# Weights packed unit by unit into rows of 4 KB, and a shorter ring of rounded weights in the second block

## The chip, the cores and the metric

The kernel runs on the 8 cores of one Trainium2 chip, two dies of four cores, as eight independent programs: nothing is exchanged between cores. Each core has a matrix engine (TensorE, PE in the profile), a vector engine (VectorE, DVE), a scalar engine (ScalarE, ACT), GpSimd (POOL) and SyncE (SP), which here issues every transfer from the main memory (HBM) to the on-chip memory (SBUF) on one queue that feeds 16 DMA engines. The metric is the device time in microseconds of the slowest core. The kernel before takes 757.59 us (median of three runs, 755.57 to 758.62).

## The reference, cut to what matters

The model is two transformer-like blocks over a sequence of 512 tokens with 1024 features, all in float32.

```python
# first block, twice (l = 0, 1)
h = rmsnorm(x, norm_g[l]);  z = h @ w_in[l]
o_gla = gla_mix(...) * silu(g_gate)                  # chunked gated linear attention
q = rmsnorm(c_q) @ w_uq[l];  kv = rmsnorm(c_kv) @ w_ukv[l]
o_mla = block_causal_attention(q, k, v) * silu(m_gate)
x = x + concat([o_gla, o_mla]) @ w_out[l]

# second block, once
proj = rmsnorm(x, g_mix) @ w_in_2                    # q, k, v | u, v of the gating unit | gates
merged = gates0 * (y_attn @ w_branch_attn) + gates1 * (y_sgu @ w_branch_sgu)
h = x + merged @ w_out_2
h = h + memory_cross_attention(rmsnorm(h), rmsnorm(mem), w_q_cross, w_kv_cross, w_o_cross)
gt, up = split(rmsnorm(h, g_ffn) @ w_gate_up)        # 1024 x 5632
h = h + (silu(gt) * up) @ w_down                     # 2816 x 1024
return rmsnorm(h, g_final)
```

Every core computes the first block for the part of the sequence that its own tokens can see, and the second block in the end only for its own 64 tokens. So every core reads all the weights, about 107 MB.

## The kernel before, in words

**Units.** The weights are cut into 204 units. A unit is at most 128 partitions x 1024 float32 (512 KB): `kk` blocks of 128 rows (mostly two) by `n` columns (mostly 512). The list is built in the order of use. In memory a unit's row is `kk` separate runs, for most weights two of 2 KB. The 44 gate/up units of the feed-forward part (FFN) take 256 gate columns and 256 up columns per row, so their runs are 1 KB, and each such unit is loaded with two transfers of 256 KB. The first unit kind of each layer takes 448 and 16 columns, in two transfers.

**Slots.** A unit is loaded into a slot (a raw buffer of 4 KB per partition). Slots come from many places of SBUF that are free at that time. `joins` says at which unit a slot joins the list of free slots, and after which event; units take slots in turn. `load_units` on SyncE goes through the units in order: it waits until the unit's slot is free, then issues its transfer. It runs in order, so a unit whose slot is not free holds up all later ones.

**Split and direct units.** For products with float32r operands a unit is split: ScalarE rounds it (`w_hi`, line 1084) and VectorE or GpSimd subtracts (`w_lo`, lines 1486 and 2226), into row `ring_row(u)` of two rounded buffers of `HRING` = 6 rows each. A row is written again only when TensorE is done with the unit that had it (`ring_before`, six split units earlier). For a core's own 64 tokens the weights are used `direct` from the slot (`own_product`, line 880): four matmul records for a unit, each with 512 moving columns. TensorE waits there for the DMA itself (`w_raw`).

**The second block's order.** After the norm: k2p (4 units, split), q2 (8, direct), k2n (2, split), v2p (4, split), scores, v2n (2, split), u (4, direct), sv (4, split), the gates g0 to g3 (16, direct), bs and ba (6, direct), kc (4, split), wo2 (8, direct), cross attention (vc, qc, oc; 12 units, of which vc's 4 are split), and the FFN: 11 chunks of four gate/up units and two down units, all direct, 66 units. A chunk on TensorE is 24 records of line 880 and 8 of line 898 (`turn`, which moves the result back to features on partitions). Counting units from the first of k2p as unit 0 there are 140; the FFN begins at unit 74.

**Late slots.** Eight slots lie in the rounded buffers themselves (`w_rings`, `RING_SLOTS`). They join at FFN unit 16, after the last split product (`vc`, part 2). Four slots in `a_raw` join at unit 36 after the product v2n.

Of the kernel before, what the change touches and what calls it, by code (L numbers as in the profile page):

```python
# [31 lines left out]
DEPTH = 2  # L32
# [3 lines left out]
QK = NOPE + ROPE  # L36
# [3 lines left out]
RANK = 16  # L40
# [9 lines left out]
AW = 768  # L50
# [39 lines left out]
def alibi_slopes():  # L90

    def pow2(n):
# [64 lines left out]
def program(nc, ctx, known, a, out):  # L157
# [211 lines left out]
    units, blocks = [], {}  # L369

    def stream(key, src, k_tiles, n, per=2, view=None):


        ids = []
        if type(src) is not list:
            src = [(src, 0)]
        for k0 in range(0, k_tiles, per):
            kk = min(per, k_tiles - k0)
            ids.append((len(units), kk))
            units.append(([(part_[k0 * P:(k0 + kk) * P], at_) for part_, at_ in src], kk, n, view))  # L380
        blocks[key] = ids

    w_in, w2 = a["w_in"], a["w_in_2"][0]
    for l in range(DEPTH):
        w = w_in[l]
        stream(("c", l), [(w[:, COL_C:COL_C + C_W], 0), (w[:, COL_LR:COL_LR + RANK], C_W)], DK, C_W + RANK)
        stream(("v", l), w[:, COL_V:COL_V + 512], DK, 512)
        stream(("qk", l), w[:, COL_QK:COL_QK + 512], DK, 512)
        stream(("gg", l), w[:, COL_GG:COL_GG + 512], DK, 512)
        for b in range(2):  # L390
            stream(("ukv", l, b), a["w_ukv"][l][:, b * 512:(b + 1) * 512], 1, 512)
        for b in range(2):
            stream(("uq", l, b), a["w_uq"][l][:, b * 2 * QK:(b + 1) * 2 * QK], 2, 2 * QK)
        stream(("mg", l), w[:, COL_MG:COL_MG + 512], DK, 512)
        for part_, r in (("wog", 0), ("wom", 512)):
            for b in range(2):
                stream((part_, l, b), a["w_out"][l][r:r + 512, b * 512:(b + 1) * 512], 4, 512)
    stream(("k2p",), w2[:, AW + 256:2 * AW], DK, 512)
    for b in range(2):
        stream(("q2", b), w2[:, b * 384:(b + 1) * 384], DK, 384)  # L400
    stream(("k2n",), w2[:, AW:AW + 256], DK, 256, per=4)
    stream(("v2p",), w2[:, 2 * AW + 256:3 * AW], DK, 512)
    stream(("v2n",), w2[:, 2 * AW:2 * AW + 256], DK, 256, per=4)
    stream(("u",), w2[:, COL2_U:COL2_U + 512], DK, 512)
    stream(("sv",), w2[:, COL2_SV:COL2_SV + 512], DK, 512)
    for b in range(4):
        stream(("g", b), w2[:, COL2_G + b * 512:COL2_G + (b + 1) * 512], DK, 512)
    for b in range(2):
        stream(("bs", b), a["w_branch_sgu_2"][0][:, b * 512:(b + 1) * 512], 4, 512)
    for b in range(2):  # L410
        stream(("ba", b), a["w_branch_attn_2"][0][:, b * 512:(b + 1) * 512], 2, 512)
    stream(("kc",), a["w_kv_cross_2"][0][:, 0:512], DK, 512)
    for b in range(2):
        stream(("wo2", b), a["w_out_2"][0][:, b * 512:(b + 1) * 512], DK, 512)
    w_vc = a["w_kv_cross_2"][0][:, 512:1024]
    stream(("vc", 0), w_vc[0:D // 2], DK // 2, 512)
    stream(("qc",), a["w_q_cross_2"][0], DK, 512)
    for part_ in range(1, 3):
        stream(("vc", part_), w_vc[(part_ + 1) * D // 4:(part_ + 2) * D // 4], DK // 4, 512)
    for b in range(2):  # L420
        stream(("oc", b), a["w_o_cross_2"][0][:, b * 512:(b + 1) * 512], 4, 512)
    gu = a["w_gate_up_2"][0].rearrange("r (g f) -> r g f", g=2)

    def ffn_in(i):
        stream(("gu", i), gu[:, :, i * FFW:(i + 1) * FFW], DK, 512, view=2)

    def ffn_out(i, halves=range(2)):
        for b in halves:
            stream(("dn", i, b), a["w_down_2"][0][i * FFW:(i + 1) * FFW, b * 512:(b + 1) * 512], 2, 512)

    ffn_in(0)
    ffn_in(1)
    for i in range(2, FFN):
        ffn_in(i)
        ffn_out(i - 2)
    for b in range(2):
        ffn_out(FFN - 2, [b])
        ffn_out(FFN - 1, [b])
# [1974 lines left out]
```

## Time and profile before

| what | before |
|---|---|
| median of three runs | 757.59 us (755.57 to 758.62) |
| profiled execution | 760.3 us |
| its span on the slowest core (core 0) | 758.2 us |
| spans of the eight cores | 749.1 to 758.2 us |
| PE busy | 686.8 us, 91% |
| DVE, ACT, POOL busy | 376.3, 313.8, 130.6 us |
| DMA, share of 16 engines | 50.5%, 109.41 MB, 73442 packets |
| HBM read over the span | 144 GB/s |
| chain that ended last | PE 66%, DVE 15%, DMA 6%, ACT 5%, SyncE's queue 4% |

The span runs from the first to the last instruction of one core; the profiled execution was 2.1 us longer than its span. "GB/s" is what the core's 16 DMA engines moved; "DMA share" is how busy they were on average. "PEclk" is the clock granted to TensorE, as a share of 2.4 GHz. A record of the trace gives its start and duration; matmuls overlap, so the pace of matmuls is read from the distance of starts, not from one duration.

### The profile page before, as it was taken

Reading aid. Unit: us, or ns where it says so; the run is one execution under the profiler, and the core shown is the slowest. Engines: PE = TensorE matmul, PEld = TensorE weight load, DVE = VectorE, ACT = ScalarE, POOL = GpSimd, SP = SyncE. Lnnn points to the kernel's source line nnn. Section 1 sums busy time; section 2 is a strip of 40 time slices with the busy share of each in tenths; the row PEclk is TensorE's granted clock in tenths of the full one; section 3 lists DMA queues with packets and bytes.
Section 4 is the critical chain, followed back from the end, with each engine's and each line's share of the span. In section 5 each row is a group of like instructions: output and inputs, shape, how many; then the busy total and the mean of one; then the engine's idle time right before and its main releaser. Section 6 shows DMA issues by size and latency. Waiting matters only on the chain.

```text
span 758.2 us, 9410 instructions; the slowest of 8 cores (749.1 to 758.2 us)
## 1 busy us (share of the span) xinstructions
PE 686.8 (91%) x3507; PEld 502.6 (66%) x3507; DVE 376.3 (50%) x827; ACT 313.8 (41%) x627; POOL 130.6 (17%) x85
## 2 busy tenths in 40 slices
PE   3999998979998989999899898879999997998875
PEld 3788787868755889978788665668856755332212
DVE  5886665593375533407549447564674452300003
ACT  4534366675163453226477536254262232200001
POOL 0957323002022064332400201000000000000000
PEclk9999999997999989999999799989999999888887
DMA  8443223122022043321624401956789999999993
GB/s 232 110 143 107 77 65 96 56 83 75 8 50 54 0 109 89 89 69 27 162 62 125 134 1 37 253 153 167 246 217 314 306 280 273 289 259 294 291 290 112
DMA packets 73487, 110.01 MB, mean 145 GB/s; under 512 B 7150, under 2 KB 37858, under 8 KB 73442
## 3 DMA queue, kind: packets, MB, share of 16 engines
q1 hardware_dynamic: 73442, 109.41, 50.5%
q8 instruction: 28, 0.46, 0.3%
q14 instruction: 17, 0.14, 0.1%
HBM read 109.13 MB, written 0.26 MB: 144 GB/s over the span
## 4 chain that ended last, share of the span: by engine, by line
PE 66%; DVE 15%; DMA 6%; ACT 5%; SPq 4%; issue 3%; DVEq 0%; ACTq 0%
PE psum L637 40%; PE psum L880 8%; SPq L2285 4%; PE psum L601 3%; DMA w_late<-in_w_gate_up 3%; PE psum L898 2%; PE psum L833 2%; PE psum L835 2%; DVE w_lo L1486 2%; PE psum L666 2%; PE psum L668 2%; PE psum L667 2%; PE psum L855 1%; ACT w_hi L1084 1%; DMA w_rings<-in_w_gate_up 1%
## 5 line engine op out<-in xcount | busy, mean ns | idle before, releaser
L2226 POOL TENSOR_TENSOR w_lo<-w_raw,w_hi 128x1024 fp32r<-128x1024 f32 (+3 forms) x43 | 99.5, 2337 | 269.3 <-ACT w_hi L1084 269.3
L637 PE MATMUL psum<-a_hl,w_hi 128*128 128x512 f32 (+2 forms) x480 | 140.7, 379 | 2.4 <-DVE a_hl L1544 2.4
L637 PE MATMUL psum<-w_hi,a_hl 128*128 128x512 f32 (+2 forms) x432 | 134.5, 392 | 2.7 <-DVE a_hl L1544 2.7
L637 PEld LDWEIGHTS psum<-w_hi,a_hl 128*128 128x128 f32 x432 | 94.0, 231 | 14.4 <-POOL w_lo L2226 1.9
L637 PEld LDWEIGHTS psum<-a_hl,w_hi 128*128 128x128 f32 x480 | 89.7, 195 | 18.7 <-DVE a_hl L1544 2.0
L637 PE MATMUL psum<-a_hl,w_lo 128*128 128x512 f32 (+2 forms) x240 | 90.8, 378 | 0.0
L637 PE MATMUL psum<-w_lo,a_hl 128*128 128x512 f32 (+2 forms) x216 | 84.5, 391 | 0.0
L1084 ACT ACTIVATE w_hi<-w_raw 128x1024 fp32r<-128x1024 f32 (+3 forms) x58 | 57.5, 1021 | 15.7 <-DMA w_raw<-in_w_in 13.2
L637 PEld LDWEIGHTS psum<-w_lo,a_hl 128*128 128x128 f32 x216 | 50.0, 231 | 5.1
L637 PEld LDWEIGHTS psum<-a_hl,w_lo 128*128 128x128 f32 x240 | 46.8, 195 | 7.7
L2179 DVE TENSOR_TENSOR f_prod<-psum,f_silu 128x128 f32<-128x128 f32 x11 | 3.2, 292 | 91.1 <-ACT f_silu L1457 91.1
L1445 ACT ACTIVATE stage<-psum 128x512 f32<-128x512 f32 x11 | 6.6, 597 | 76.9 <-PE psum L880 76.9
L1582 DVE TENSOR_TENSOR x<-x,psum 128x512 f32<-128x512 f32 x14 | 9.6, 687 | 37.5 <-PE psum L637 37.4
L855 PE MATMUL psum<-probs_t,v_m 128*128 128x384 f32 (+3 forms) x64 | 18.7, 433 | 8.0 <-ACT probs_t L1295 7.8
L1486 DVE TENSOR_TENSOR w_lo<-w_raw,w_hi 128x1024 fp32r<-128x1024 f32 x15 | 18.0, 1219 | 13.9 <-ACT w_hi L1084 13.9
L691 PE MATMUL psum<-ident,xn 128*128 128x128 f32 x88 | 14.7, 328 | 10.5 <-DVE xn L1568 5.0
L666 PE MATMUL psum<-w_hi,a_hl 128*128 128x512 f32 x56 | 22.5, 402 | 0.2
L668 PE MATMUL psum<-w_hi,a_hl 128*128 128x512 f32 x56 | 22.1, 395 | 0.0
L667 PE MATMUL psum<-w_lo,a_hl 128*128 128x512 f32 x56 | 22.1, 395 | 0.0
L855 PEld LDWEIGHTS psum<-probs_t,v_m 128*128 128x128 f32 x64 | 11.4, 189 | 15.7 <-ACT probs_t L1295 7.0
L691 PEld LDWEIGHTS psum<-ident,xn 128*128 128x128 f32 x88 | 12.4, 170 | 12.8 <-DVE xn L1568 5.7
L898 PEld LDWEIGHTS psum<-fold_rs,stage 128*128 128x128 f32 x96 | 13.6, 219 | 11.0 <-issue 10.9
(381 smaller groups left out, 1255.6 us busy)
## 6 DMA issues: line engine op xcount, KB each, us to landing
w_raw<-in_w_in SPq DMA_DIRECT2D x33, 512.0 KB, 4.8
w_raw<-in_w_out SPq DMA_DIRECT2D x14, 512.0 KB, 4.5
a_raw<-in_w_gate_up SPq DMA_DIRECT2D x18, 256.0 KB, 8.4
w_late<-in_w_gate_up SPq DMA_DIRECT2D x18, 256.0 KB, 8.0
w_rings<-in_w_down SPq DMA_DIRECT2D x9, 512.0 KB, 11.3
w_more<-in_w_in SPq DMA_DIRECT2D x7, 512.0 KB, 8.4
w_raw<-in_w_in SPq DMA_DIRECT2D x7, 448.0 KB, 4.7
w_first<-in_w_in SPq DMA_DIRECT2D x6, 512.0 KB, 6.7
```

The lines of the kernel that those rows point to most:

```text
L637: ins = nc.tensor.matmul(ps, lhs, rhs, start=(first and k == 0 and i == 0), stop=(final and k == total - 1 and i == 2))
L666: nc.tensor.matmul(ps, xh, wh[:, j, :], start=(k == 0), stop=False)
L667: nc.tensor.matmul(ps, xh, wl[:, j, :], start=False, stop=False)
L668: ins = nc.tensor.matmul(ps, xl, wh[:, j, :], start=False, stop=(k == total - 1))
L691: ins = nc.tensor.transpose(cols(banks[k]) if callable(cols) else banks[k][:, cols], xn[:, t, k * P:(k + 1) * P], ident[:, :])
L855: ins = nc.tensor.matmul(ps[:, seen], v_m[:, j, h, :], probs_t[:, j, seen], start=(j == 0), stop=(j == T - 1))
L880: ins = nc.tensor.matmul(ps[HALVES[j % 2], 0:n], lhs(k), raw[:, j, :], start=(first and k < 2), stop=(final and k >= total - 2), skip_grou ...
L898: ins = nc.tensor.matmul(ps[:, m * OWN:(m + 1) * OWN], stage_of(part_)[:, f * P:(f + 1) * P], by[:, :], start=True, stop=True)
L1084: nc.scalar.activation(w_hi[:, ring_row(u), 0:kk * n_], raw_view(u), ACT.Copy).then_inc(sems["w_hi"], act.mark("w_hi", u))
L1486: v.tensor_tensor(w_lo[:, ring_row(u), 0:kk * n_], raw_view(u), w_hi[:, ring_row(u), 0:kk * n_].bitcast(F32), ALU.subtract).then_inc(sems[ ...
L2226: g.tensor_tensor(w_lo[:, ring_row(u), 0:kk * n_], raw_view(u), w_hi[:, ring_row(u), 0:kk * n_].bitcast(F32), ALU.subtract).then_inc(sems[ ...
L2285: load(dst, src, **kw).then_inc(sems[sem], sp.mark(sem, by=16))
```

## The change

The host lays the weights out anew: one array `weights` of 204 x 128 x 1024 float32, in which unit u's partition p is one row of 4 KB that holds that partition's `kk` blocks one after the other. The values and their order in the slot are the same. `load_units` issues one transfer per unit, whatever its kind. So a full unit is 128 runs of 4 KB, lying back to back, instead of 256 runs of 2 KB or 512 runs of 1 KB.

The rounded buffers keep six rows in the first block. From the second block's fifth split unit on only four of them are used (`OWN_RING`), so a row is reused after four split units instead of six. The other two rows of both buffers, four slots, join at unit 18 (`JOIN_R`), after the last product of the first block; the four rows still in use give eight slots at FFN unit 16, as eight joined there before. In all there are four slots more.

```diff
-RING_SLOTS = 8
+RING_SLOTS = 12
+OWN_RING = 4
+JOIN_R = 18
...
+    first_split = turn_of[blocks[("k2p",)][0][0]]
+
     def ring_row(u):
-        return turn_of[u] % HRING
+        n = turn_of[u]
+        return n % HRING if n < first_split else (first_split + (n - first_split) % OWN_RING) % HRING

     def ring_before(u):

-        return split_units[turn_of[u] - HRING] if turn_of[u] >= HRING else None
+        n = turn_of[u]
+        if n >= first_split + OWN_RING:
+            return split_units[n - OWN_RING]
+        return split_units[n - HRING] if n >= HRING else None
...
-    slots += [w_rings[:, s, :] for s in range(RING_SLOTS)]
+    rows = [(first_split + i) % HRING for i in range(OWN_RING, HRING)]
+    rows += [s for s in range(HRING) if s not in rows]
+    slots += [w_rings[:, s + half_, :] for part_ in (rows[0:HRING - OWN_RING], rows[HRING - OWN_RING:]) for half_ in (0, HRING)
+              for s in part_]
...
+    u_ = first_own + JOIN_R
+    joins[u_] = joins.get(u_, []) + [(IN_RINGS + s_, ("psum_ready", "wom", 1, 1, T - 1), n_units) for s_ in range(2 * (HRING - OWN_RING))]
...
-                dst = raw_view(u).rearrange("p (k n) -> p k n", k=kk)
-                for src, col in parts:
-                    if view:
-                        for k in range(kk):
-                            put(f"w_raw{slot_sem[slot_of[u]]}", dst[:, k, :].rearrange("p (g f) -> p g f", g=view),
-                                src[k * P:(k + 1) * P], key=("w_raw", u))
-                    else:
-                        put(f"w_raw{slot_sem[slot_of[u]]}", dst[:, :, col:col + src.shape[1]],
-                            src.rearrange("(k p) n -> p k n", p=P), key=("w_raw", u))
+                put(slot_semaphore(slot_sem[slot_of[u]]), raw_view(u), a["weights"][u, :, 0:kk * n_], key=("w_raw", u))
...
+def packed_weights(inputs):
+    units, _ = weight_units()
+    out = np.zeros((len(units), P, UNIT), np.float32)
+    for u, (kk, n, pieces) in enumerate(units):
+        at = 0
+        for name, l, row, col, width in pieces:
+            block = np.asarray(inputs[name])[l, row:row + kk * P, col:col + width].reshape(kk, P, width)
+            for k in range(kk):
+                out[u, :, k * n + at:k * n + at + width] = block[k]
+            at += width
+    return out
```

Where the order moves: first SyncE around the end of the first block. Rows name slot and source, in brackets the semaphore they wait for. Before, from unit 16 (`w_old`, part of v2p) to unit 27:

```order
L2285 DMA w_old<-in_w_in 128x2x512 [waits exps]
L2285 DMA w_old<-in_w_in 128x2x512 [waits w_split]
L2285 DMA w_raw<-in_w_in 128x4x256 [waits w_split] x2
L2285 DMA sg_b<-in_b_sgu_own 128x256 [waits psum_ready]
L2285 DMA mem<-in_mem 128x2x1024
L2285 DMA w_first<-in_w_in 128x2x512 [waits w_split_dve]
L2285 DMA w_raw<-in_w_in 128x2x512 [waits w_split_dve]
L2285 DMA w_temp<-in_w_in 128x2x512 [waits w_split_dve]
L2285 DMA w_more<-in_w_in 128x2x512 [waits w_used] x2
```

Now, on the same stretch:

```order
L2305 DMA w_old<-in_weights 128x1024 [waits exps]
L2305 DMA w_old<-in_weights 128x1024 [waits w_split]
L2305 DMA w_rings<-in_weights 128x1024 [waits psum_ready]
L2305 DMA w_rings<-in_weights 128x1024
L2305 DMA sg_b<-in_b_sgu_own 128x256 [waits psum_ready]
L2305 DMA mem<-in_mem 128x2x1024
L2305 DMA w_rings<-in_weights 128x1024 x2
L2305 DMA w_raw<-in_weights 128x1024 [waits w_split] x2
L2305 DMA w_first<-in_weights 128x1024 [waits w_split_dve]
L2305 DMA w_raw<-in_weights 128x1024 [waits w_split_dve]
L2305 DMA w_more<-in_weights 128x1024 [waits w_used] x2
```

The four new slots come in as units 18 to 21, and what was unit 18's slot is now unit 22's.

Second, ScalarE between the products k2p and v2p. The rows of line 1084 round the units of k2n, v2p and v2n; k, q and v are copies out of the accumulators. Before:

```order
L1084 ACTIVATE w_hi<-w_ffn 128x1024 [waits w_used,w_raw28]
L1084 ACTIVATE w_hi<-w_old 128x1024 [waits w_used,w_raw25]
L1084 ACTIVATE w_hi<-w_old 128x1024 [waits w_raw24]
L1084 ACTIVATE w_hi<-w_raw 128x1024 [waits w_used,w_raw0]
L1351 ACTIVATE k<-psum 128x256 [waits psum_ready]
L1084 ACTIVATE w_hi<-w_raw 128x1024 [waits psum_ready,w_raw1]
L1351 ACTIVATE k<-psum 128x256
L1354 ACTIVATE q<-psum 128x384 [waits psum_ready]
```

Now:

```order
L1104 ACTIVATE w_hi<-w_ffn 128x1024 [waits w_raw28]
L1104 ACTIVATE w_hi<-w_old 128x1024 [waits w_used,w_raw25]
L1104 ACTIVATE w_hi<-w_old 128x1024 [waits psum_ready,w_raw24]
L1104 ACTIVATE w_hi<-w_rings 128x1024 [waits w_used,w_raw30]
L1371 ACTIVATE k<-psum 128x256
L1104 ACTIVATE w_hi<-w_rings 128x1024 [waits w_used,w_raw31]
L1371 ACTIVATE k<-psum 128x256
L1374 ACTIVATE q<-psum 128x384 [waits psum_ready]
```

The instructions stand in the same order; the two `w_rings` rows (the units of v2n) now wait for the first and second unit of v2p, four split units earlier, and the copies of k and q stand behind them.

Third, SyncE where the FFN's units begin to be loaded, before:

```order
L2285 DMA a_raw<-in_w_gate_up 128x2x256 [waits psum_ready]
L2285 DMA a_raw<-in_w_gate_up 128x2x256 x3
L2285 DMA a_raw<-in_w_down 128x2x512 x2
L2285 DMA w_ffn<-in_w_gate_up 128x2x256 x2
L2285 DMA w_ffn<-in_w_gate_up 128x2x256 [waits psum_ready]
L2285 DMA w_ffn<-in_w_gate_up 128x2x256
```

Now:

```order
L2305 DMA a_raw<-in_weights 128x1024 [waits psum_ready]
L2305 DMA a_raw<-in_weights 128x1024 x3
L2305 DMA w_ffn<-in_weights 128x1024
L2305 DMA w_ffn<-in_weights 128x1024 [waits psum_ready] x2
L2305 DMA w_rings<-in_weights 128x1024 x2
L2305 DMA g_fin<-in_g_final 128x1024 [waits psum_ready]
```

The first row is FFN unit 16 in both; it waits for the same product, and a unit is now one row instead of two.

## Rows read from the trace of the kernel before

**Rows 1.** Page, part 2: DMA share in tenths, 40 slices of 18.95 us.

```profile
DMA  8443223122022043321624401956789999999993
```

**Rows 2.** Spans and granted clocks of two of the eight cores.

```profile
core 0: 758.2 us, clock 0.947
...
core 4: 757.4 us, clock 0.967
```

**Rows 3.** Stretches of core 0: length, busy time of each engine, granted clock, DMA, GB/s.

```profile
552.30:745.00 192.70, 175.84 (x886) 86.33 (x888) 52.66 (x116) 43.66 (x79) 0.00 (x0) 0.90 0.97 285
...
648.00:747.00 99.00, 87.62 (x346) 29.90 (x348) 5.80 (x23) 11.30 (x25) 0.00 (x0) 0.82 0.97 282
```

**Rows 4.** Waits of PE on DMA, first and last of ten: total, times, longest.

```profile
PE psum L880 <- DMA w_late<-in_w_gate_up: 2.8, 4, 1.0
...
PE psum L880 <- DMA w_temp<-in_w_down: 0.2, 1, 0.2
```

**Rows 5.** Timeline of PE, one chunk of the FFN: start, duration, operation, count.

```profile
670.03 2.33 PE L880 MATMUL psum<-a_raw,f_prod 128*64 128x512 f32 x8
...
676.50 1.29 PE L898 MATMUL psum<-fold_rs,stage 128*128 128x64 f32 x8
677.72 2.33 PE L880 MATMUL psum<-w_rings,f_prod 128*64 128x512 f32 x8
```

**Rows 6.** Timeline of PE among the gates, at the full clock.

```profile
571.78 3.65 PE L880 MATMUL psum<-a_raw,mix_own 128*64 128x512 f32 x16
575.37 1.10 PE L898 MATMUL psum<-fold,stage 128*128 128x64 f32 x8
576.31 0.93 PE L601 MATMUL psum<-ident,p 128*128 128x128 f32 x7
```

**Rows 7.** Stretches of cores 5, 3, 4 and 5: columns as in rows 3.

```profile
560.00:615.00 55.00, 54.83 (x380) 35.57 (x380) 27.97 (x54) 15.39 (x29) 0.00 (x0) 1.00 0.99 302
560.00:615.00 55.00, 54.83 (x382) 35.61 (x382) 27.95 (x54) 15.66 (x30) 0.00 (x0) 1.00 1.01 316
640.00:730.00 90.00, 72.00 (x319) 24.86 (x317) 8.25 (x25) 10.48 (x22) 0.00 (x0) 0.94 0.98 280
640.00:730.00 90.00, 72.09 (x334) 24.87 (x330) 8.55 (x26) 10.90 (x22) 0.00 (x0) 0.99 0.98 288
```

**Rows 8.** DMA packets of core 0 from 560 to 615, and from 640 to 730.

```profile
DMA packets 8688, 16.80 MB, mean 305 GB/s; under 512 B 512, under 2 KB 512, under 8 KB 8684
DMA packets 21542, 25.41 MB, mean 282 GB/s; under 512 B 1273, under 2 KB 17315, under 8 KB 21537
```

**Rows 9.** DMA of core 0 from 1 to 11 us in slices of 0.25 us, and a stretch.

```profile
GB/s 0 0 0 0 16 115 180 131 344 393 346 393 440 285 428 344 262 229 66 0 16 197 295 262 344 279 197 328 344 328 311 262 197 197 162 249 343 306 285 283
...
5.00:10.00 5.00, 1.20 (x5) 1.01 (x6) 3.28 (x14) 3.05 (x5) 0.00 (x0) 1.00 0.93 226
```

**Rows 10.** Timelines: three of SyncE's issues, and the last record of vc on PE.

```profile
538.21 1.50 SPq L2285 DMA_DIRECT2D w_raw<-in_w_in  x2
552.31 1.91 SPq L2285 DMA_DIRECT2D a_raw<-in_w_in  x4
...
644.91 5.60 SPq L2285 DMA_DIRECT2D a_raw<-in_w_gate_up  x4
...
634.78 0.40 PE L637 MATMUL psum<-w_hi,m_hl 128*128 128x512 f32 x1
```

**Rows 11.** Timelines of PE, ACT and DVE around the products v2p and scores.

```profile
532.17 0.48 PE L637 MATMUL psum<-w_hi,a_hl 128*128 128x512 f32 x1
543.58 2.81 PE L934 MATMUL psum<-k,q 64*64 64x256 f32 x24
...
531.17 1.06 ACT L1084 ACTIVATE w_hi<-w_raw 128x1024 fp32r<-128x1024 f32 x1
...
544.71 1.00 DVE L2056 SCALAR_TENSOR_TENSOR p<-dist,st,psum 128x256 f32<-128x256 f32 x2 [5.39 <-PE psum L934]
```

**Rows 12.** The chain that ended last, where the FFN ends.

```profile
747.05 0.70 DVE x L1984
```

More of the change, by code:

```diff
@@ L110 @@
     "v_copied", "vm_copied", "vmem_copied", "w_hi", "w_split", "w_split_dve", "w_used", "ws_masked",
-    "wst_copied", "x", "x_half", "x_hi", "x_rs", "x_split", "x_squares", "xn", "xn_act", "y_hi", "y_split", "ya", "yc", ] + [f"w_raw{slot}" for slot in range(RRING + MORE_SLOTS + LATE_SLOTS + LAST_SLOTS + TEMP_SLOTS + OLD_SLOTS + FFN_SLOTS + RING_SLOTS) if
+    "wst_copied", "x", "x_half", "x_hi", "x_rs", "x_split", "x_squares", "xn", "xn_act", "y_hi", "y_split", "ya", "yc", ] + [f"w_raw{slot}" for slot in range(RRING + MORE_SLOTS + LATE_SLOTS + LAST_SLOTS + TEMP_SLOTS + OLD_SLOTS + FFN_SLOTS + RING_SLOTS - T) if
@@ L367, in run_columns @@
         return part_[:, :, P:KEPT].rearrange("p k (q i) -> p k q i", q=2)[:, :, :, OWN:P].bitcast(F32)
[L369 to L438, printed above, removed]
+    units, blocks = weight_units()
     n_units = len(units)
@@ L509, in program @@
     joins[first_ffn + JOIN_C] = [(s, ("psum_ready", "vc", 2, 1), n_units) for s in
-                                 [LAST + half_ + s_ for s_ in range(half_)] + [IN_RINGS + s_ for s_ in range(RING_SLOTS)]]
+                                 [LAST + half_ + s_ for s_ in range(half_)] + [IN_RINGS + s_ for s_ in range(2 * (HRING - OWN_RING), RING_SLOTS)]]
     for u_, *joining in (
@@ L524, in program, with slot_semaphore @@
         free.append((slot, ("w_used" if u in direct else "w_split", u), last_unit))
+    def slot_semaphore(n):
+        return f"w_raw{n}" if n < FIRST + RING_SLOTS - T else f"load_x{n - (FIRST + RING_SLOTS - T)}"
     def raw_view(u):
-        _, kk, n, _ = units[u]
+        kk, n, _ = units[u]
         return slots[slot_of[u]][:, 0:kk * n]
@@ L1079, in round_until @@
                     continue
-                _, kk, n_, _ = units[u]
+                kk, n_, _ = units[u]
                 act.wait_ge(*done("w_raw", u))
@@ L1481, in split_low @@
         def split_low(u):
-            _, kk, n_, _ = units[u]
+            kk, n_, _ = units[u]
             dve.wait_ge(sems["w_hi"], at("w_hi", u))
@@ L2221, in lo_until @@
                     continue
-                _, kk, n_, _ = units[u]
+                kk, n_, _ = units[u]
                 pool.wait_ge(sems["w_hi"], at("w_hi", u))
@@ L2293, in load_units @@
                 u = loaded[0]
[L2294 removed]
+                kk, n_, _ = units[u]
                 if freed_by[u] is not None:
                     sp.wait_ge(*done(*freed_by[u]))
[L2297 to L2305 removed]
+                put(slot_semaphore(slot_sem[slot_of[u]]), raw_view(u), a["weights"][u, :, 0:kk * n_], key=("w_raw", u))
                 loaded[0] += 1
@@ L2391 @@
     shared["gains"] = np.concatenate(gains)
+    shared["weights"] = packed_weights(inputs)
     in_maps = []
```

68 lines of the change are left out of this document (61 added, 7 removed).

## The prediction

> **What bounds the kernel now.** I read the page's slices first. The DMA engines are mostly idle for 24 of 40 slices and sit at 9 tenths from slice 30 to slice 38 [rows 1]. So the transfers bound nothing in the first block, and they may bound the end. The stretches tell the size: from 552.3 us, where SyncE issues unit 36 after a pause [rows 10], to 745 us the engines are 0.97 busy at 285 GB/s [rows 3]. Against this stand the needs of TensorE. The list of waits shows it waiting on DMA at line 880 under ten names, 11.0 us in all, the longest 2.8 us [rows 4]; all of it is in the FFN, 648 to 747 us, where TensorE is busy 87.62 of 99 us [rows 3]. The reader is to see two bounds close together: a DMA stream that has no slack over 193 us, and a TensorE that would be only slightly faster without it.
>
> Core 0 sets the time, core 4 is 0.8 us behind [rows 2]. In the FFN core 0's granted clock is 0.82 on average [rows 3]; among the gates it was 1.00, and the pace tells the same: 16 records from 571.78 to 575.37, 224 ns each, and a turn of 8 in 0.94 us [rows 6], against 24 records from 670.03 to 676.50, 270 ns each, and a turn in 1.22 us [rows 5]. 0.82 is neither of the two levels 1.2 and 2.4 GHz, but lies at 0.81 for nearly all of the stretch. The other cores' clock from 640 to 730 us is 0.94 to 0.99 in the two shown, with less PE busy time (72 us of 90) [rows 7]: they wait more on the same transfers.
>
> **DMA, what a run of 4 KB is worth.** The rate with runs of 2 KB is that from 560 to 615 us: 302 to 316 GB/s over eight cores, mean 307.6 [rows 7]. From 640 to 730 us two thirds of the bytes come in runs of 1 KB: 280 to 288, mean 283.8 [rows 7]. The packets confirm the sizes: 16.80 MB in 8688, and 25.41 MB in 21542 [rows 8]. The 1 KB part alone is then 273.3 GB/s (1/283.8 = 2/3 of 1/273.3 + 1/3 of 1/307.6). With 16 engines a packet takes 59.9 ns at 1 KB and 106.5 ns at 2 KB, so 46.6 ns for a KB and 13.3 ns for a packet; 4 KB would take 199.7 ns, 328 GB/s. This is an estimate. Its bounds: below, no gain beyond 2 KB, 307.6. Above, x at the start is loaded in four transfers of 512 KB whose rows are 4 KB and lie back to back, as the new units do, and the eight slices from 3 to 5 us show 285 to 440, mean 372 GB/s [rows 9], though in a short burst. I take 328, which lies between.
>
> Sum: from unit 36 to the end there are 104 units of 524,288 bytes and the last gain of the same size, 55.05 MB. In 2 KB runs (60 units, 31.5 MB) they need 102.3 us, in 1 KB runs (44 units, 23.07 MB) 84.4 us, the gain 1.6 us: 188.3 us, against 192.7 measured, so 4.4 us belong to the start. Now 55.05 / 0.328 + 4.4 = 172.2 us: the last unit lands at 724.5 instead of 745. At 307.6 it is 735.7, at 372 it is 704.7. From the last landing to the first addition of the result [rows 12] it was 2.05 us.
>
> The Trainium skill (DMA: Bandwidth & Descriptors, section Why small descriptors are slow) has a fixed overhead of about 3 cycles for a packet beside one cycle for 32 bytes. By that, 1 KB would be 4.5% slower than 2 KB, and rows 7 give 12.5%; the trace disagrees, its packets cost more. By the page's rule 4 KB would bring 2.3% over 2 KB and 6.9% over 1 KB, the stream would take 7.6 us less, and the kernel too.
>
> **TensorE, what remains.** The FFN is 11 chunks. At the slow clock one takes 6.47 + 1.22 = 7.69 us without a wait [rows 5], all 84.6 us; begun at 648.0 it ends at 732.6, not 747.05 [rows 12]. That is 14.4 us less: the 11.0 us of listed waits and 3.4 us of restarts that the waits caused. At the full clock a chunk takes 24 x 0.224 + 0.94 = 6.3 us, 69.6 in all, end at 717.6. The end is the later of the two bounds: max(732.6, 724.5 + 2.05) = 732.6, so TensorE at 0.81 sets it, with 6 us of cover over the DMA. Where a core runs at the full clock, DMA sets it: 726.6.
>
> **The four more slots.** They cost SyncE a few waits and give little by themselves. Units 18 and 19 now wait for the first block's last product instead of an earlier rounding; they are first rounded at 528 and 531 us [rows 11], some 30 us after that product. Units up to 35 are issued up to four units earlier, but unit 36 still waits for v2n: before, SyncE had nothing to issue between 539.7 and 552.3 [rows 10], and by then everything older has landed in either kernel. After 552 the DMA queue is never empty, so a slot that is free earlier only lengthens the queue. Value: 0, bounds -2 us (a fuller start at 552) and +1. The waits that come nearer: FFN unit 16 waits for vc, whose last record ends at 635.2; it was issued at 644.9 [rows 10]. At 328 GB/s, by 635.2 us (635.2 - 556.7) x 0.328 = 25.7 MB have landed, 49 units, up to unit 84, which is FFN unit 10. Five units are still in the queue, so the wait is covered; it would cost at 372 GB/s, where the DMA had little left to do (3 us, but then 704.7 leaves 28 us of cover).
>
> **Four rows for rounding.** ScalarE now waits for v2p's first two units before it rounds v2n, and the copies of k and q stand behind. The product v2p begins at 532.17 and ends at 543.58 [rows 11], four units at 2.85 us: the second is used up by 537.9. Then one rounding of 1.06 us [rows 11] and three copies, about 1.3 us: ready at 540.3, needed at 543.58 by the scores. VectorE sat idle for 5.39 us before the scores [rows 11], which hides two subtractions pushed back. So 0, with 3.3 us of cover; if it failed it would cost at most 3 us. Later split units are 8 to 22 units apart and find their rows free.
>
> **Elsewhere.** Fewer issues on SyncE (44 fewer, plus the small ones of each layer) lie beside work; x lands as before, since it is ahead of the weights in the queue. 0, bounds -1 and +0.5 us.
>
> **Sum against the profiled execution.** 760.3 - 14.4 = 745.9 us (span 743.8). The median of three runs is 2.7 us below that execution, so the forecast is 743 us.
>
> **Rivals.**
> 1. *TensorE gets its clock back, DMA becomes the bound.* For: six cores ran nearer to 1.00 in the FFN. Against: they did so while they waited; without waits all eight are as dense as core 0. End at 726.6 on the slowest, -20.4: 737; if also the DMA runs near 372, end at 717.6, -29: 728. Beside it: the Trainium skill (TensorE: Matmul & The Clock Gate, Part 1) says to budget 1.95 GHz, not 2.4, for sustained dense matmuls on all cores; core 0's 0.81 agrees, and by it this rival doesn't come true.
> 2. *A 4 KB run is hardly better than 2 KB.* For: paired cores already draw 615 GB/s together. At 307.6 the end is 735.7 + 2.05 = 737.8, -9.3: 748. The skill's rule above ends near it, at 750.
> 3. *The gain is given back.* The clock falls to 0.81 earlier, among the gates, because more transfers run beside. From 560 to 615 TensorE is busy 54.83 of 55 us at 1.00 [rows 7]; at 270 instead of 224 ns that costs 11.3 us and leaves -3.1: 754.5; half of it 749. Against: nothing there waits for a transfer now, so TensorE gets no denser.
> 4. *Slower: packed rows are read slower than scattered ones.* All 16 engines then read one stretch of 512 KB in step. The place is the stream from 552.3. It decides below 292 GB/s (55.05 MB in 188.3 us); at 280, the lowest of rows 7, the stream takes 8.3 us more: 766. For it speaks the start: from 5 to 10 us, when the last of x's 4 KB rows were in the queue, only 226 GB/s at a share of 0.93 [rows 9], which would be 243 at full share, and +38 us. Against: the slices just before it, at 372, are purer; the dip holds the small rows of the gains.
> 5. *The change doesn't do what it says.* If the packets kept their old size, nothing would move but the slots: within 2 us of 757.6.
>
> **Chances.** Forecast (740 to 747) 0.50; rival 1 0.19; rival 2 and the half form of 3 together 0.18 (747 to 753.8); no change within 0.5% 0.07 (rival 3 in full and rival 5); slower 0.06 (rival 4). What a measurement of this kernel can tell from no change is about 0.5%, 3.8 us. Faster is then 0.87. The range 733 to 753 leaves out the far end of rival 1 and what is at or above no change. The forecast's own range is 740 to 747.
>
> **What would show it.** Packets near 27,000 instead of 73,442, and 320 to 340 GB/s from 560 us on. In the FFN: no waits of line 880 on DMA on core 0, chunks of 7.7 us at a clock of 0.81 or 6.3 us at 1.00; PE from 648 to about 733. Before the FFN the same times as now, within 1 us, the scores at 543.6 after the rounding. The prediction is wrong if the rate stays under 300, if the clock falls before 645 us, or if scores or gates start later.

## The result, and the profile after

The changed kernel takes 740.6 us (median of four runs, 740.2 to 741.7). The kernel before took 757.6 us (755.6 to 758.6) beside it. The ratio is 0.978, 95% interval 0.976 to 0.980, so 17.0 us are gone. That lies in the forecast's range (740 to 747), but TensorE's clock in the FFN was not the forecast one, and the mechanism that sets the end is that of rival 1. One of the forecast's own signs of being wrong was seen: the clock fell before 645 us, on cores 0 to 3. And core 1 began the FFN at 652.6 us where the forecast had 648.0.

The page of the changed kernel, parts 2 and 3 (columns as in rows 1 and 8; the queue's line gives packets, MB and share):

```profile
PEclk9999999998999999999999899999898999989998
DMA  8813114021111014320323320446918999999993
...
DMA packets 32719, 110.01 MB, mean 149 GB/s; under 512 B 4270, under 2 KB 5282, under 8 KB 32674
...
q1 hardware_dynamic: 32674, 109.41, 46.3%
```

The same bytes now come in 32,674 packets instead of 73,442 (about 27,000 were forecast), and the share of the DMA engines fell from 50.5 to 46.3%. Core 1, the slowest together with core 5, in stretches (columns as in rows 3): two long ones, the FFN up to the addition of its last part, and two short ones around v2p and among the gates.

```profile
560.00:640.00 80.00, 77.14 (x477) 50.13 (x477) 38.62 (x85) 24.48 (x45) 0.00 (x0) 0.96 0.99 325
640.00:725.00 85.00, 79.16 (x380) 32.52 (x379) 8.84 (x27) 12.76 (x26) 0.00 (x0) 0.94 0.99 324
652.63:727.20 74.57, 71.36 (x346) 28.43 (x348) 5.80 (x23) 11.30 (x25) 0.00 (x0) 0.98 0.98 323
...
525.00:540.00 15.00, 15.00 (x87) 13.71 (x86) 11.76 (x24) 4.51 (x6) 0.00 (x0) 0.82 0.90 295
560.00:575.00 15.00, 15.00 (x71) 8.24 (x70) 8.52 (x28) 5.10 (x9) 0.00 (x0) 0.81 1.00 316
```

The FFN's row answers to the second of [rows 3]: 282 GB/s have become 323, the clock 0.82 has become 0.98, and the stretch is 74.6 us long instead of 99. The DMA share is still 0.98: the stream got faster, it did not get slack. The last two rows show something the kernel before did not have in its profile: two episodes at 0.82 and 0.81 of 2.4 GHz, neither of the two levels 1.2 and 2.4 GHz, before the FFN.

One chunk of the FFN on core 1 (timeline of PE; columns as in rows 5), and PE's waits on DMA in the FFN:

```profile
679.67 1.94 PE L900 MATMUL psum<-w_rings,f_prod 128*64 128x512 f32 x8
681.43 3.60 PE L900 MATMUL psum<-w_rings,own_g 128*64 128x512 f32 x16
684.97 1.10 PE L918 MATMUL psum<-fold_rs,stage 128*128 128x64 f32 x8
686.00 1.08 PE L900 MATMUL psum<-w_rings,f_prod 128*64 128x512 f32 x4
...
PE psum L900 <- DMA a_raw<-in_weights: 2.2, 4, 0.8
PE psum L900 <- DMA w_ffn<-in_weights: 0.6, 1, 0.6
PE psum L900 <- DMA w_late<-in_weights: 0.4, 1, 0.4
PE psum L900 <- DMA w_rings<-in_weights: 0.2, 1, 0.2
```

From 679.67 to 686.00 a chunk takes 6.33 us; at 0.81 it took 7.69 [rows 5]. The waits fell from 11.0 [rows 4] to 3.4 us, but they have not gone. The chain that ended last goes through them (start, length, what):

```profile
698.75 3.68 PE psum L900 x17
702.42 20.60 DMA w_ffn<-in_weights
...
723.07 1.08 PE psum L900 x4
724.14 1.04 PE psum L918 x8
725.18 1.95 PE psum L900 x8
...
727.21 0.70 DVE x L2004
```

The addition that stood at 747.05 [rows 12] stands at 727.21, and a transfer, not TensorE, is what it hangs on.

The further runs were made on other chips than this comparison, where single pairs of cores often ran at a lower clock for part of an execution, whatever the kernel. So beside each ratio stands the mean span of those cores whose own mean granted clock was 0.96 or more, over all runs of a kernel, with its standard error. That mean is 750.6 +- 0.2 us for the kernel before (164 spans; 750.5 and 750.7 on the two chips) and 735.3 +- 0.3 us for the three kernels with runs of 4 KB there (66 spans); the changed kernel on the first chip had 735.5 +- 0.4 (28 spans). So a core that nothing disturbs is 15.3 us faster. Below, such cores are called undisturbed.

### The profile page after: what moved, and what is told of

Same layout as the page of the kernel before. It is cut to its first block, busy times and chain, and to the rows that moved or that the text cites. A ratio compares the mean times of both kernels' runs of the same rounds, so it can differ in the third digit from the quotient of the medians.

```text
span 738.3 us, 9360 instructions; the slowest of 8 cores (731.8 to 738.3 us)
## 1 busy us (share of the span) xinstructions
PE 675.6 (91%) x3507; PEld 504.4 (68%) x3507; DVE 376.7 (51%) x827; ACT 313.7 (42%) x627; POOL 130.6 (18%) x85
## 2 busy tenths in 40 slices
DMA packets 32719, 110.01 MB, mean 149 GB/s; under 512 B 4270, under 2 KB 5282, under 8 KB 32674
## 3 DMA queue, kind: packets, MB, share of 16 engines
q1 hardware_dynamic: 32674, 109.41, 46.3%
## 4 chain that ended last, share of the span: by engine, by line
PE 71%; DVE 16%; ACT 5%; DMA 3%; issue 3%; DVEq 0%; ACTq 0%
PE psum L657 41%; PE psum L900 12%; DMA w_ffn<-in_weights 3%; PE psum L918 3%; PE psum L621 2%; DVE w_lo L1506 2%; PE psum L853 2%; PE psum L686 2%; PE psum L687 2%; ACT w_hi L1104 2%; PE psum L688 2%; PE psum L855 2%; PE psum L875 1%; DVE states L1857 1%; DVE st L1545 1%
## 5 line engine op out<-in xcount | busy, mean ns | idle before, releaser
L1104 ACT ACTIVATE w_hi<-w_raw 128x1024 fp32r<-128x1024 f32 (+3 forms) x55 | 54.4, 1019 | 7.9 <-DMA w_raw<-in_weights 7.9
L657 PEld LDWEIGHTS psum<-w_lo,a_hl 128*128 128x128 f32 x216 | 50.5, 234 | 5.0
L1506 DVE TENSOR_TENSOR w_lo<-w_raw,w_hi 128x1024 fp32r<-128x1024 f32 x12 | 14.6, 1220 | 13.9 <-ACT w_hi L1104 13.9
L1142 ACT ACTIVATE xn<-x 128x1024 f32<-128x1024 f32 (+1 forms) x11 | 10.8, 980 | 20.8 <-DVE x L1612 14.9
## 6 DMA issues: line engine op xcount, KB each, us to landing
a_raw<-in_weights SPq DMA_DIRECT2D x23, 512.0 KB, 15.3
```

The lines of the kernel that those rows point to most:

```text
L657: ins = nc.tensor.matmul(ps, lhs, rhs, start=(first and k == 0 and i == 0), stop=(final and k == total - 1 and i == 2))
L1104: nc.scalar.activation(w_hi[:, ring_row(u), 0:kk * n_], raw_view(u), ACT.Copy).then_inc(sems["w_hi"], act.mark("w_hi", u))
L1506: v.tensor_tensor(w_lo[:, ring_row(u), 0:kk * n_], raw_view(u), w_hi[:, ring_row(u), 0:kk * n_].bitcast(F32), ALU.subtract).then_inc(sems[ ...
```

## The experiments

### Only the layout, only the slots

`e1_layout_only` takes the changed kernel and sets back the numbers of its slots:

```diff
-RING_SLOTS = 12
-OWN_RING = 4
+RING_SLOTS = 8
+OWN_RING = 6
```

> The new layout in rows of 4 KB, with six rounding rows and eight late slots as before, so without the four more slots. Theory A (the rate of the transfers brings the whole gain): 17 us below the kernel before, within 1.5 us of the full change, near 740.6; packets near 32,700 and 315 to 325 GB/s from 560 us on. Theory B (the four more slots let the stream start fuller at 552 us, and part of the gain is theirs): the four units that are then missing ahead of 552 us are 2.1 MB, 6.5 us at 320 GB/s, so 747.

`e2_slots_only` keeps them and gives `load_units` its old arrays and transfers:

```diff
-                put(slot_semaphore(slot_sem[slot_of[u]]), raw_view(u), a["weights"][u, :, 0:kk * n_], key=("w_raw", u))
+                for name_, l_, row_, col_, width_ in units[u][2]:
+                    put(slot_semaphore(slot_sem[slot_of[u]]), dst[:, :, at_col:at_col + width_],
+                        a[name_][l_][row_:row_ + kk * P, col_:col_ + width_].rearrange("(k p) n -> p k n", p=P), ...)
```

> The four more slots and the shorter ring of rounded rows, with the old weight arrays and their runs of 1 and 2 KB. Theory A: within 2 us of the kernel before, 755.6 to 759.6, packets 73,400. Theory B: the four more units ahead of 552 us make the stream end up to 2.1 MB earlier, at 283.8 GB/s 7.4 us, so about 750 where the DMA is the bound.

Layout alone: ratio 0.983 (0.974 to 0.992), undisturbed cores 735.2 +- 0.6 us. Slots alone: 0.999 (0.988 to 1.010), 751.4 +- 0.8 us. So the layout is the whole gain, and theory B with its 6 to 7 us is out. The stretch from 560 to 640 us, core 1 with the layout and core 2 with the slots:

```profile
560.00:640.00 80.00, 77.39 (x487) 51.09 (x486) 41.19 (x87) 26.26 (x47) 0.00 (x0) 1.00 1.01 333
```

```profile
560.00:640.00 80.00, 79.23 (x469) 51.58 (x467) 36.91 (x78) 23.13 (x42) 0.00 (x0) 0.89 0.99 307
```

Over the eight cores the means of this stretch are 327 and 306 GB/s (the two kernels of the first comparison: 326 and 300; the kernel before in a second profile, `e10_before_again`: 305).

### What it is in the layout: length of a run, or back to back

`e3_runs_of_2k`, `e4_rows_scattered`, `e9_runs_of_1k` and `e11_2k_scattered` change only the order of the packed array and the source of the transfer, one transfer per unit in each.

```diff
 # e3: a unit is [k][partition][n]: back to back, runs of 2 KB (e9: [k][half][partition][n/2], 1 KB)
+src_ = a["weights"][u].rearrange("p n -> (p n)")[0:P * kk * n_].rearrange("(k p n) -> p k n", k=kk, p=P)
 # e4: [partition][unit][1024]: runs of 4 KB, no two of a unit adjacent
-    out = np.zeros((len(units), P, UNIT), np.float32)
+    out = np.zeros((P, len(units), UNIT), np.float32)
 # e11: [half][partition][unit][512]: runs of 2 KB, none adjacent
+    out = np.zeros((2, P, len(units), UNIT // 2), np.float32)
```

> The changed kernel with each unit packed as its blocks of rows one after the other: the whole unit still lies in 512 KB back to back and is one transfer, but a partition's row is two runs of 2 KB. Theory A, with the length of a run as what counts (307.6 GB/s at 2 KB against the 320 to 328 at 4 KB): the stream ends at 735.7 and the kernel is 9 to 11 us slower than the full change at most, 750 to 751; packets near 57,000. Rival C (what counts is that a transfer reads one stretch back to back and is a single one, not the length of its runs): the same time as the full change, 740.6, and the same rate of 320 GB/s.

> The changed kernel with its runs of 4 KB kept, but laid out by partition first: the 128 rows of a unit lie 835,584 bytes apart instead of back to back. Theory A (length of a run): within 1.5 us of the full change, 740.6. Rival C (back to back counts): the rate falls toward the 307.6 of the old runs or below, 750 or more.

> The changed kernel with each unit packed in 512 KB back to back and loaded by one transfer, but in runs of 1 KB, four to a partition. Packets near 107,000. The prediction's packet cost (13.3 ns a packet and 46.6 ns a KB, from the old arrays) gives 273 GB/s where the stream is the bound, and 28 us more than with packed runs of 2 KB: 770 on cores at the full clock. The runs so far (packed: 317 GB/s at 2 KB, 329 at 4 KB from 560 to 640 us, so 7.6 ns a packet and 47.9 ns a KB with 16 engines) give 295 GB/s and 13 us more than the 742.4 of packed 2 KB: 755. If the latter holds, part of what the old arrays lost came from how their rows were scattered or split over two transfers, not from the size of a packet.

> The changed kernel with each unit loaded by one transfer in runs of 2 KB, but no two runs next to each other in memory: the array is laid out by half, partition, unit, so that runs lie 417,792 bytes apart. Packets 59,300. Packed runs of 2 KB gave 317 GB/s from 560 to 640 us and 742.4 on cores at the full clock; the old arrays, also with runs of 2 KB there, 305. Theory H (scattered rows are what made the old arrays slower by a further 3.5%): 305 GB/s, and 55.05 MB more slowly by 6.8 us, 749. Rival I (it is something else in the old arrays, since runs of 4 KB lost nothing by being scattered): 317 GB/s and 742.

| layout | packets | GB/s, 560 to 615 us | GB/s, 560 to 640 us | ratio to the kernel before | span, undisturbed cores |
|---|---|---|---|---|---|
| old arrays (e2) | 73,442 | 315 | 306 | 0.999 (0.988 to 1.010) | 751.4 +- 0.8 |
| packed, 1 KB (e9) | 112,034 | 291 | 291 | none (763 to 802 us beside 755 to 776) | 755.7 +- 1.1 |
| packed, 2 KB (e3) | 59,298 | 317 | 317 | 0.986 (0.976 to 0.997) | 742.4 +- 0.6 |
| scattered, 2 KB (e11) | 58,786 | 310 | 312 | 0.993 (0.989 to 0.997) | 744.6 +- 0.4 |
| scattered, 4 KB (e4) | 32,674 | 323 | 326 | 0.982 (0.969 to 0.995) | 735.9 +- 0.6 |
| packed, 4 KB (e1) | 32,674 | 324 | 327 | 0.983 (0.974 to 0.992) | 735.2 +- 0.6 |

GB/s are means of the eight cores of one profile. e9 and e11 ran on one chip, the others on the second. The ratios go by the slowest core, and by them alone the packed layouts can't be told apart; the order rests on the last column.

One row for each of e9 (core 2), e3 (core 2), e11 (core 0) and e4 (core 3), in this order:

```profile
560.00:640.00 80.00, 76.45 (x486) 50.36 (x485) 39.41 (x86) 25.07 (x47) 0.00 (x0) 1.00 0.97 293
```

```profile
560.00:640.00 80.00, 76.45 (x487) 50.67 (x485) 37.98 (x81) 24.92 (x46) 0.00 (x0) 0.99 1.01 315
```

```profile
560.00:640.00 80.00, 75.89 (x485) 49.16 (x485) 36.06 (x74) 23.11 (x43) 0.00 (x0) 0.99 0.99 313
```

```profile
560.00:640.00 80.00, 79.45 (x472) 52.06 (x471) 38.32 (x84) 21.51 (x39) 0.00 (x0) 0.89 0.98 328
```

The share is 0.97 to 1.01 in each, so the rate is that of a full queue. Length of a run counts: from 1 to 2 to 4 KB, all packed, 291, 317, 327 GB/s from 560 to 640 us, and 755.7, 742.4, 735.2 us. Lying back to back counts for nothing at 4 KB (e4 against e1), so rival C falls. At 2 KB e11 lies between its two theories, 2.2 us above e3; its 5 GB/s are no more than two profiles of the kernel before differ by (300 and 305), so a small cost of scattered 2 KB runs is likely but not shown. With 16 engines a packet takes 56.4, 103.4 and 200.2 ns: 47.0 ns for the second KB and 96.8 for the next two. By the first two a packet costs 9.4 ns beside its bytes, by the last two 6.6; if each rate is divided by its mean share (0.98, 1.01, 0.99), 6 and 10. These are estimates, and their difference says nothing. The second theory of e9 (295 GB/s, 755) came within 4 GB/s and 1 us; the prediction's packet cost (273 GB/s, 770) is out.

The Trainium skill (DMA: Bandwidth & Descriptors, section Why small descriptors are slow) puts about 3 cycles on a packet beside one for each 32 bytes. An estimate from these figures makes 2 KB 4.5% faster than 1 KB. The packed runs show 9% from 560 to 640 us, and 7% from 640 to 725 us (291 and 311 GB/s), so it is too low here.

The kernel before loads runs of 1 KB too, in the FFN, and they begin to come before 640 us. Its core 0 from 560 to 640 us; then, from 560 to 615 us, core 0 of e2 and core 0 of e11:

```profile
DMA packets 15003, 23.71 MB, mean 296 GB/s; under 512 B 882, under 2 KB 6024, under 8 KB 14999
```

```profile
DMA packets 9156, 17.31 MB, mean 315 GB/s; under 512 B 539, under 2 KB 917, under 8 KB 9152
```

```profile
DMA packets 8881, 17.17 MB, mean 312 GB/s; under 512 B 522, under 2 KB 522, under 8 KB 8877
```

Up to 615 us that core had 512 packets under 2 KB [rows 8], up to 640 us it had 6,024. So the 306 GB/s of the old arrays are a mixture, and only the stretch to 615 us compares 2 KB with 2 KB. There the old arrays have 308, 309 and 315 GB/s in three profiles (before, `e10_before_again`, e2), and e11 has 310: no difference is left to explain. What was expected before e11 took the 305 of the mixed stretch for a rate of 2 KB runs. In the FFN, 640 to 725 us, two thirds of the old arrays' bytes come in runs of 1 KB. Packed 1 KB (291) and scattered 2 KB (307) in these shares would give 296 GB/s; the old arrays gave 284, 292 and 293. What the remaining 1 to 4% are, two transfers of 256 KB for a unit or where the rows lie, was not tested.

Of the steps from 751.4 to 735.2 us, no run shorter than 2 KB and one transfer for each unit bring 6.8 (751.4 to 744.6), packing 2.2, runs of 4 KB 7.2. Most of the 6.8 lies in the FFN: its 34.6 MB at 293 and at 307 GB/s differ by 5.6 us, an estimate.

### Two transfers for a unit

```diff
+                for h_ in range(0, P, P // 2):
+                    put(slot_semaphore(slot_sem[slot_of[u]]), raw_view(u)[h_:h_ + P // 2],
+                        a["weights"][u, h_:h_ + P // 2, 0:kk * n_], key=("w_raw", u))
```

> The changed kernel, packed in rows of 4 KB, but each unit loaded by two transfers of 64 partitions (256 KB each) instead of one of 128. Packets 32,700 as in the full change. Theory J (two transfers for a unit are part of why the old FFN units were slow: 290 GB/s where packed runs of 1 KB and 2 KB in the same shares would give 301): 3 to 4% below the 329 GB/s, near 317, and 742 on cores at the full clock. Rival K (the number of transfers does not matter at this size): 329 GB/s and 735.

Both theories missed: the ratio is 1.071 (1.061 to 1.082), 797 to 820 us. Seven of the eight cores of its profile had a mean clock below 0.95, so part of that may be the clock's; the four spans at 0.96 or more are 772.2 +- 1.8 us on average, 5% above the 735.3. Core 4 from 560 to 640 us, and the page's packets:

```profile
560.00:640.00 80.00, 75.44 (x460) 49.72 (x457) 39.65 (x82) 25.59 (x42) 0.00 (x0) 0.95 1.04 231
...
DMA packets 35984, 110.03 MB, mean 136 GB/s; under 512 B 7534, under 2 KB 8546, under 8 KB 35938
```

The packets are still of 4 KB, but the engines are full at 231 GB/s, so a packet takes 284 ns instead of 200. The cost is not that there are two transfers of 256 KB; most old FFN units had two, and their stretch ran at 280 to 298 GB/s on the cores of two profiles, with packets of 1 KB. Those covered 128 partitions each, these cover 64. The Trainium skill (SBUF — State Buffer, section Door 1: The DMA port swizzle) says that partitions 0 to 63 reach only eight of the sixteen ports through which DMA writes, about 218 GB/s. The 231 are 6% above that. Transfers of both halves stood in one queue here, and that they hardly overlapped is inferred from the rate. Whether the ports are the cause no run shows by itself.

### The clock of TensorE in the FFN

`e5_change_again` and `e10_before_again` are the two kernels unchanged.

> The changed kernel once more, with a second profile. Theory D (TensorE's clock in the FFN is drawn anew for each pair of cores and each execution, and does not belong to the kernel): on cores whose mean granted clock is 0.96 or more the span is that of the first profile, 735.5 us on average, and the DMA sets the end; a core that is at 0.81 in the FFN takes 750 us, as two cores did with the rows scattered; the stretches at 0.81 lie on other cores than in the first profile. Rival E (the clock is a property of the kernel): FFN at 1.00 and the two stretches at 0.81 near 530 and 570 us on the same four cores again.

> The kernel before, a second profile. Theory D (the clock is drawn anew for each pair of cores): pairs at the full clock in the FFN wait for transfers 15 us or more and have spans of 750; a pair at 0.81 in the FFN waits less and ends within 3 us of the others, since the stream of transfers bounds both; it need not be cores 0 and 1. Rival E (the clock belongs to the kernel): cores 0 and 1 at 0.81 in the FFN again and nothing else below 0.9.

Core 1 of the changed kernel again, in the two stretches that were at 0.82 and 0.81:

```profile
525.00:540.00 15.00, 15.00 (x104) 11.46 (x101) 11.71 (x25) 6.14 (x7) 0.00 (x0) 1.00 0.78 232
560.00:575.00 15.00, 15.00 (x74) 8.16 (x70) 10.43 (x30) 7.92 (x13) 0.00 (x0) 1.00 1.01 306
```

They are at 1.00 now, and instead cores 4 to 7 had a low clock in the first block (core 4, 250 to 450 us, then the FFN):

```profile
250.00:450.00 200.00, 193.20 (x961) 175.51 (x960) 93.39 (x181) 92.99 (x192) 51.25 (x22) 0.83 0.25 82
640.00:725.00 85.00, 76.49 (x377) 31.63 (x377) 9.70 (x29) 15.47 (x33) 0.00 (x0) 0.98 1.00 326
```

The kernel before, core 4 and then core 0, in this second profile:

```profile
250.00:450.00 200.00, 192.50 (x962) 175.11 (x961) 93.39 (x182) 93.59 (x192) 51.26 (x22) 0.84 0.27 82
640.00:725.00 85.00, 69.35 (x324) 25.69 (x323) 9.11 (x27) 13.22 (x29) 0.00 (x0) 0.98 0.99 292
```

```profile
640.00:725.00 85.00, 71.01 (x330) 25.72 (x331) 8.54 (x26) 11.28 (x23) 0.00 (x0) 0.98 0.99 298
```

Cores 0 and 1 of the kernel before had 0.82 in the FFN in the first profile [rows 3] and 0.96 to 0.98 in this one. And with the 4 KB runs of e4, cores 2 and 3 had it (below), beside cores 0 and 1 of the same die at 0.99 and 0.98. Rival E falls. The stretches at 0.81 come to a pair of cores or to a whole die, in the first block or in the FFN, and to either kernel: over the runs on these chips 49 of 132 pairs had a mean clock below 0.95 with the kernel before, 26 of 60 with runs of 4 KB, 8 of 16 with the kernel of the next part, where TensorE waits for nothing in the FFN; in the first comparison it was none of 16 with the changed kernel. What decides when a pair gets one was not found. Theory D held in what these runs can show: undisturbed cores repeat (734.9 +- 0.4 us), and the stretches at 0.81 lie elsewhere each time. Neither of the two profiles has a pair at 0.81 in the FFN; e4 has one, its two cores took 750 us.

### TensorE without the transfers

`e8_light_ffn` loads only the first quarter of each row in 49 of the 66 FFN units, 19.3 MB less, so its result is not the model's; all else is the changed kernel.

```diff
+        def part_n(u, n):
+            return n // 4 if u >= blocks[("gu", 0)][0][0] and freed_by[u][0] in ("w_used", "w_split") else n
```

> The changed kernel, but 49 of the 66 FFN units load only their first quarter of columns (128 KB instead of 512 KB), 19.3 MB less; every instruction of TensorE stays. It takes the transfers away as a bound in the FFN. TensorE at the full clock needs 11 x 6.33 = 69.6 us from the start of the FFN. Theory D: the clock stays at 1.00 on most pairs, 4 to 5 us less than the full change on those, span 731. The prediction's step (a TensorE without waits for transfers is taken to 0.81 in the FFN): 84.6 us for the FFN on all cores, 10 us more than the full change, near 750.

The FFN on core 0 and on core 2 of it, from its first product to its last:

```profile
650.89:720.87 69.98, 69.97 (x352) 29.00 (x352) 7.36 (x26) 11.48 (x26) 0.00 (x0) 1.00 0.42 135
```

```profile
653.95:738.67 84.72, 84.72 (x352) 33.33 (x352) 7.74 (x26) 11.86 (x27) 0.00 (x0) 0.81 0.36 112
```

Both are dense to 0.01 us. Six cores did it in 69.98 or 69.99, two in 84.72 and 84.73 us. On six cores a dense TensorE was not taken to 0.81, but a pair that is at 0.81 is bound by TensorE: in e4, with all its transfers, core 2 needed the same 84.72 us.

```profile
655.99:740.71 84.72, 84.72 (x352) 33.33 (x352) 7.74 (x26) 11.85 (x27) 0.00 (x0) 0.81 0.84 273
```

Undisturbed cores took 728.9 +- 0.5 us here. So in the changed kernel the transfers still cost such a core 6.4 us of its 735.3, and in the kernel before 21.8 of its 750.6.

### Starting the stream earlier

`e6_later_joins` gives SyncE something to issue where it stood, and `e7_joins_and_gain` also moves the load of the last gain.

```diff
-    joins[blocks[("kc",)][0][0] + 8] = [(LATE + s, ("psum_ready", "dv"), n_units) for s in range(1, LATE_SLOTS)]
+    joins[blocks[("kc",)][0][0] + 13] = [(LATE + s, ("psum_ready", "dv"), n_units) for s in range(1, LATE_SLOTS)]
-    joins[blocks[("g", 2)][0][0]] = [(LAST + s, ("psum_ready", "v2n", 2), n_units) for s in range(half_)]
+    joins[blocks[("g", 2)][0][0] + 3] = [(LAST + s, ("psum_ready", "v2n", 2), n_units) for s in range(half_)]
 # e7 only
-        load_past("hT", "ffn", 1, look=EARLY - HRING)
+        load_past("hT", "ffn", 1, look=EARLY - HRING + 6)
```

> The changed kernel with the four a_raw slots joining at the unit three later (unit 39 instead of 36) and the late slots at the unit five later. SyncE was held from 535.5 to 553.2 us for v2n and from 577.4 to 589.9 us for dv. Theory F (on a core at the full clock the stream of transfers is the bound, and it starts too late): three units more are issued before 552 us, the stream ends up to 4.9 us earlier and TensorE, whose own end is 722.3 after a start at 652.6, becomes the bound: 4 to 5 us less on such cores, 731 instead of 735.5. Rival G (the queue never runs dry where it matters): the same within 1 us. Packets unchanged.

> As the last one, and the row of the last gain is loaded six units later, so that SyncE no longer stands 7.6 us (644.8 to 652.4) for the transpose ahead of the FFN. Theory F: 0 to 1 us more than the later joins alone, since the queue holds several units then. Rival G: no difference between the three.

DMA of core 0 from 530 to 570 us in slices of 1 us, the changed kernel (e5), then e6:

```profile
GB/s 377 377 311 234 291 250 340 201 127 20 279 299 37 0 0 0 0 0 0 0 0 16 0 0 0 82 360 410 356 393 393 422 401 324 332 352 324 234 180 279
DMA packets 2190, 8.00 MB, mean 200 GB/s; under 512 B 243, under 2 KB 243, under 8 KB 2188
```

```profile
GB/s 234 242 291 328 320 283 66 156 385 406 299 283 172 254 127 4 0 0 0 16 0 0 41 365 295 360 274 414 410 426 406 336 311 242 242 307 262 303 315 307
DMA packets 2595, 9.48 MB, mean 237 GB/s; under 512 B 287, under 2 KB 287, under 8 KB 2593
```

The hole of 12 us becomes one of 7, and 1.5 MB more, three units, have come by 570 us. Undisturbed cores: 732.5 +- 0.4 us (e6) and 732.5 +- 0.6 (e7), 2.8 us less than the 735.3; 4 to 5 were expected. The ratios to the kernel before (0.976, interval 0.964 to 0.988; 0.979, 0.967 to 0.991) can't be told from the 0.978 of e5 (0.969 to 0.988) beside them. So theory F holds on undisturbed cores at a little over half its size, and rival G falls for the joins. Moving the gain brought nothing that can be measured, which both had allowed. What the earlier stream brings is less than the slowest core's clock lets one see.

## Why the prediction was right and wrong

**DMA rate: right, with two terms off that cancel.** Forecast 328 GB/s from 560 us on; measured 326 as the mean of eight cores from 560 to 640 us and 323 in core 1's FFN. The forecast went from the old arrays' 307.6 at 2 KB with 13.3 ns for a packet. A packet costs about 7 to 9 ns (e3, e9, e1), and packed 2 KB runs give 317. The 13.3 ns rest on the FFN's 283.8 GB/s of a single profile: in the second one the kernel before had 292 there, and even that is below the 296 of clean runs of the same sizes. Rival 2 (4 KB like 2 KB) and rival 4 (back to back is slower) fell: 317 to 327, and e4 equals e1.

**The last landing: right; what follows it was mis-sized.** Forecast 724.5 us, measured 723.0 for the transfer on the chain. "From the last landing to the first addition 2.05 us" was 4.2: four products, a turn and eight products stand behind it. Together 727.2 against 726.6.

**TensorE: the sizes right, the level wrong.** 84.6 us for the FFN at 0.81 without waits (84.72 in e8 and e4) and 69.6 at the full clock (69.98 in e8). The step that failed is "TensorE at 0.81 sets it, with 6 us of cover over the DMA". It took core 0's clock for a property of a dense kernel. All eight cores had 1.00 from 660 to 700 us, so DMA set the end. The chance of 0.19 for rival 1 leaned in part on the 1.95 GHz that the Trainium skill (TensorE: Matmul & The Clock Gate, Part 1) says to budget for sustained dense matmuls on all cores. Here the runs agree only in part: 0.81 in the FFN on one pair, and 1.00 on the other of the same die (e8). Either level had to be carried as a case of its own, with a much higher chance than 0.19 for the full clock.

**Against the profiled execution: luck.** Rival 1 took 20.4 us off 760.3, and between the two profiles the gain was 20.1: 740.2. The forecast then took off another 2.7, since the first profile lay that far above its median. The profile after lies only 0.4 us below its own median. An end that the stream of transfers sets, worked out in the profile's own time, needed no such subtraction: 739.9 against a measured median of 740.6. Whether the pair at 0.81 caused the 2.7 us of the first profile no run separates. The forecast of 743 came near because a TensorE bound that did not come (732.6 instead of 727.2) and this subtraction erred in opposite directions.

**Slots: right**, 0 (e1 and e5 735.2 and 734.9; e2 and before 751.4 and 750.6). **The four rounding rows: right**; on core 1 of the changed kernel (ACT, then DVE with its idle time, then PE):

```profile
538.94 1.06 ACT L1104 ACTIVATE w_hi<-w_rings 128x1024 fp32r<-128x1024 f32 x1 [1.82 <-PE psum L657]
539.90 0.36 ACT L1371 ACTIVATE k<-psum 128x256 f32<-128x256 f32 x1
540.16 0.49 ACT L1374 ACTIVATE q<-psum 128x384 f32<-128x384 f32 x1
...
545.58 0.99 DVE L2076 SCALAR_TENSOR_TENSOR p<-dist,st,psum 128x256 f32<-128x256 f32 x2 [4.32 <-PE psum L954]
...
544.45 2.81 PE L954 MATMUL psum<-k,q 64*64 64x256 f32 x24
```

q is ready at 540.65 (forecast 540.3), the scores start at 544.45, and VectorE still idled 4.32 us.

**"Before the FFN the same times as now, within 1 us": missed in this profile.** From the scores to the FFN it was 104.4 us before (543.58 to 648.0, core 0) and 108.2 after (544.45 to 652.63, core 1), with the episode from 560 to 575 us in it: 15 us at 0.81 are 2.8 us more, an estimate. In e5 it is 104.4 on the same core, and 104.0 on core 4 of this profile. So it is rival 3's effect at a third of its size (11.3 us), and the transfers beside it can't be its whole cause, as e5 had the same. It cost nothing at the end, since DMA was the bound. And "no waits of line 880 on DMA on core 0", a sign of the TensorE bound, missed with that bound: the same waits, now of line 900, were 2.3 us on core 0 and 3.4 on core 1.

## What to carry to other kernels

When a stream of transfers is full, count its packets: the same bytes in longer runs came 3% (2 to 4 KB) and 7 to 9% (1 to 2 KB) faster, and one transfer over all 128 partitions was far faster than two over 64. Before two rates are compared, look that their stretches hold packets of one size. Work the end out as the later of two bounds, transfers and TensorE, at each clock seen on any core; a clock read from the slowest core of one profile is one draw of several. If executions differ in clock, compare cores of one clock instead of medians.

## What the runs showed of the hardware that was not expected

- Two transfers of 64 partitions instead of one of 128, with the same packets of 4 KB: 231 instead of 327 GB/s at a DMA share of 1.04, 5 to 7% on the kernel. The engines look busy while they move 29% less.
- The rows of a unit may lie 835,584 bytes apart at no cost (326 against 327 GB/s).
- TensorE's 0.81 fell on pairs of cores or on a die, for 15 us or for all of the FFN, and moved from execution to execution; an FFN without any wait ran at 1.00 on six cores and at 0.81 on two.
